# First projection: two slabs multiplied by unscaled x, the norm's factor applied to their results

### Which function is being tuned?

```
h = rms_norm(x, g_pre_mix)        # x * rsqrt(mean(x*x) + eps) * g
z = h @ w_in                      # 20 slabs of 128 columns
q, k, v, zu, zv = split(z)
... gelu(zu), gelu(zv)            # the kernel's slabs 0 to 7
... bias[h, rel] = rel_bias[t5_bucket(rel), h]
```

### Which lines change?

Slabs 0 and 1 are multiplied by g times x without the norm's factor, as the tiles of x arrive. Their sums go to two buffers Z, which are multiplied by the spread factor afterwards and then pass the gelu in place. The column sums of the squares stand inside that pair, the scaled x is then split as before and used for slabs 2 and 3 (again a pair) and all later ones. The bias table is made in three pieces of two matmuls, behind the spread, inside the second pair and behind it; ScalarE copies each out. TAB and HOT move to another region; the loads of the small vectors and of the first slabs come earlier; the turns stand in another order (`TURNED_BEHIND`).

```diff
+    TURNED_BEHIND = {3: (0,), 4: (1, 2), 5: (3, 4), 6: (5,), 7: (6,), 8: (7,)}
...
+        sp.dma_start(vec[:, :], vecs).then_inc(vec_loaded, 16)
+        load(0, 0)
         for k in range(KT_N):
             sp.dma_start(XT[:, k, :], xT_v[:, k, :]).then_inc(tile_loaded[k], 16)
+            if k == 1:
+                load(1, 1)
         sp.dma_start(cst[:, :], consts).then_inc(params_loaded, 16)
...
-        pool.wait_ge(tab_copied, 1)
+        pool.wait_ge(tab_copied, 3)
         pool.dma_start(tab_spill.rearrange("(h n) -> h n", h=HEADS), TAB[0:HEADS, :]).then_inc(tab_stored, 16)
...
+        def table_out(n):
+
+            act.wait_ge(tab_made, n + 1)
+            act.activation(TAB[0:HEADS, n * S:(n + 1) * S], TPf[1][0:HEADS, :], ACT.Copy,
+                           scale=-1.0).then_inc(tab_copied, 1)
...
+        for k in range(KT_N):
+            act.wait_ge(tile_loaded[k], 16)
+            act.activation(XH[:, k, :], XT[:, k, :], ACT.Identity, scale=V("g_pre_mix", k), bias=0.0).then_inc(plain_hi, 1)
+            if k == 1:
+                hi(1, 1, 0)
+            square(k, XT, (tile_loaded[k], 16))
+        act.wait_ge(slab_done, 2)
+        act.activation(Z[0][:, :], Gf[0], ACT.Copy).then_inc(psum_free[0], 1)
+        hi(2, 0, 1)
         norm_root()
-        splits(KT_N, 0)
-        act.wait_ge(params_loaded, 32)
+        act.wait_ge(slab_done, 3)
+        act.activation(Z[1][:, :], Gf[1], ACT.Copy).then_inc(psum_free[1], 1)
+        hi(3, 1, 1)
+        splits(2, 0)
+        table_out(0)
+        splits(4, 0, first=2)
+        table_out(1)
+        splits(2, 0, first=6)
+        table_out(2)
+        act.wait_ge(params_loaded, 16)
+        act.wait_ge(tab_stored, 16)
...
+        for m in range(2):
+            act.wait_ge(plain_split, KT_N + 2)
+            act.activation(Z[m][:, :], Z[m][:, :], ACT.Gelu_apprx_tanh).then_inc(plain_hi, 1)
+        for m in range(2, 8):
+            act.wait_ge(slab_done, m + 2)
+            if m > 3:
+                act.wait_ge(turned, m - 1)
+            act.activation(TT[m % 2][:, :], Gf[m % 2], ACT.Gelu_apprx_tanh).then_inc(psum_free[m % 2], 1)
+            if m == 2:
+                hi(4, 0, 2)
+            else:
+                hi(m + 2, m % 2, m // 2 + 1)
...
+        def table(n):
+
+            pe.wait_ge(hot_loaded, 32)
+            if n:
+                pe.wait_ge(tab_copied, n)
+            for half in range(2):
+                c = 2 * n + half
+                last = pe.matmul(TP[1][0:HEADS, half, :], RB[0:33, :], HOT[0:33, c * HALF:(c + 1) * HALF], start=True, stop=True)
+            last.then_inc(tab_made, 1)
+
+        pe.wait_ge(vec_loaded, 16)
+        for _ in range(8):
+            pe.matmul(TP[1][:, 1, 0:2 * P], vec[:, 0:P], vec[:, 0:2 * P], start=True, stop=True)
+        def first_stat():
+
+            pe.wait_ge(params_loaded, 16)
+            norm_stat(KT_N, SSQ)
+
+        product_pair(IN1, XH, XL, plain_split, 0, between={KT_N: first_stat})
         norm_spread()
-
+        table(0)
+        fill(6, 2)
 
         x1 = lambda m, g, b, h: product(g, b, h, XH, XL)
-        product_pair(IN1, XH, XL, x_split, 0)
...
+        product_pair(IN1 + 2, XH, XL, x_split, 0, between={5: lambda: table(1)})
+        table(2)
...
+        turn(0)
+        for m in range(4, 9):
+            product(IN1 + m, m % 2, m // 2, XH, XL)
+            for n in TURNED_BEHIND[m]:
+                turn(n)
...
+            dve.wait_ge(plain_hi, k + 1)
+            dve.scalar_tensor_tensor(out=XL[:, k, :], in0=XT[:, k, :], scalar=V("g_pre_mix", k), in1=XH[:, k, :].bitcast(F32),
+                                     op0=ALU.mult, op1=ALU.subtract).then_inc(plain_split, 1)
...
+        norm(D, RMS_EPS, first=KT_N, ahead=lambda: lo(2, 0))
+        dve.wait_ge(slab_done, 3)
+        split_norm(lambda k: V("g_pre_mix", k), None, 0, between=lambda: lo(3, 1))
+        for m in range(2):
+            dve.wait_ge(psum_free[m], 2)
+            dve.tensor_tensor(Z[m][:, :], Z[m][:, :], TPf[0], ALU.mult).then_inc(plain_split, 1)
```

More of the change, by code:

```diff
@@ L301, in build @@
     BIAS = [at(f"BIAS{b}", [P, 1920], A_XT + 8192 + 7680 * b) for b in range(2)]
-    TAB = at("TAB", [P, N_TABLE], A_XL + 0)
-    HOT = at("HOT", [P, N_TABLE], A_XL + 4 * N_TABLE)
+    TAB = at("TAB", [P, N_TABLE], A_R + 0)
+    HOT = at("HOT", [P, N_TABLE], A_R + 4 * N_TABLE)
+    Z = [at(f"Z{b}", [P, S], A_R + 8 * N_TABLE + 4096 * b) for b in range(2)]
+    assert 8 * N_TABLE + 8192 <= 32768
     LNG = at("LNG", [P, 2, ATT], A_XT + 23552)
@@ L438, in build @@
     psum_free = [sem(f"psum_free{b}") for b in range(2)]
-    params_loaded, sgu_loaded = sem("params_loaded"), sem("sgu_loaded")
+    params_loaded, sgu_loaded, vec_loaded = sem("params_loaded"), sem("sgu_loaded"), sem("vec_loaded")
     tile_loaded = [sem(f"tile_loaded{k}") for k in range(KT_N)]
@@ L444, in build @@
     x_hi, x_split = sem("x_hi"), sem("x_split")
+    plain_hi, plain_split = sem("plain_hi"), sem("plain_split")
     turned, turn_out = sem("turned"), sem("turn_out")
@@ L678, in load @@
             sp.dma_start(raw[b][:, :], slabs[g, :, :]).then_inc(raw_loaded[b], 16)
+        sp.dma_start(vec[:, :], vecs).then_inc(vec_loaded, 16)
+        load(0, 0)
         for k in range(KT_N):
             sp.dma_start(XT[:, k, :], xT_v[:, k, :]).then_inc(tile_loaded[k], 16)
+            if k == 1:
+                load(1, 1)
         sp.dma_start(cst[:, :], consts).then_inc(params_loaded, 16)
-        load(0, 0)
-        sp.dma_start(vec[:, :], vecs).then_inc(params_loaded, 16)
-        load(1, 1)
         assert IN2 % 2 == 0 and OUT2 % 2 == 1 and BY_UNITS % 2 == 0
@@ L1094, in norm_root, with splits @@
             t_root.inc(act.activation(root[:, :], var[:, :], ACT.Sqrt))
-        def splits(n, dst, bias=None, func=ACT.Identity, scale=None):
-            for k in range(n):
+        def splits(n, dst, bias=None, func=ACT.Identity, scale=None, first=0):
+            for k in range(first, first + n):
                 t_hf.wait(act, 1)
@@ L1101, in splits @@
                                bias=bias(k) if bias else 0.0).then_inc(x_hi, 1)
-        squares(XT, lambda k: (tile_loaded[k], 16))
-        hi(0, 0, 0)
-        hi(1, 1, 0)
-        norm_root()
-        splits(KT_N, 0)
-        act.wait_ge(params_loaded, 32)
+        def table_out(n):
+            act.wait_ge(tab_made, n + 1)
+            act.activation(TAB[0:HEADS, n * S:(n + 1) * S], TPf[1][0:HEADS, :], ACT.Copy,
+                           scale=-1.0).then_inc(tab_copied, 1)
+        act.preload_act_table_set("natural_log_exp_and_others")
+        hi(0, 0, 0)
+        act.wait_ge(vec_loaded, 16)
+        for k in range(KT_N):
[7 more added lines that the diff above has]
+        hi(2, 0, 1)
+        norm_root()
+        act.wait_ge(slab_done, 3)
[9 more added lines that the diff above has]
+        act.wait_ge(tab_stored, 16)
         for q in range(PHASES):
@@ L1126, in to_qk @@
             return body
[L1128 to L1142, removed]
+        for m in range(2):
[10 more added lines that the diff above has]
+                hi(m + 2, m % 2, m // 2 + 1)
         for m in range(4):
             g = IN1 + S_Q1 + m
-            hi_next(g, g % 2, g // 2)
+            if m:
+                hi_next(g, g % 2, g // 2)
             act.wait_ge(slab_done, g + 2)
@@ L1599, in product, with product_pair @@
             last.then_inc(slab_done, 1)
-        def product_pair(g, xh, xl, fresh, base, order=range(KT_N)):
+        def product_pair(g, xh, xl, fresh, base, order=range(KT_N), between={}):
             pe.wait_ge(lo_ready, g + 1)
@@ L1606, in product_pair @@
             for step in range(KT_N + PAIR_LAG):
+                if step in between:
+                    between[step]()
                 if step < KT_N:
@@ L1695, in turn @@
[L1695 to L1699, removed]
+        product_pair(IN1 + 2, XH, XL, x_split, 0, between={5: lambda: table(1)})
+        table(2)
+        def turn(n):
+            b = n % 2
+            if n < 2:
+                pe.wait_ge(plain_hi, KT_N + n + 1)
+                pe.wait_ge(tab_copied, 3)
+            else:
+                pe.wait_ge(psum_free[b], n // 2 + 2)
+                pe.wait_ge(turn_out, n - 1)
+            src = Z[n] if n < 2 else TT[b]
@@ L1700, in turn @@
             for t in range(NT):
-                last = pe.transpose(TP[par][:, t // 4, (t % 4) * P:(t % 4 + 1) * P], TT[b][:, t * P:(t + 1) * P], ident)
+                last = pe.transpose(TP[b][:, t // 4, (t % 4) * P:(t % 4 + 1) * P], src[:, t * P:(t + 1) * P], ident)
             last.then_inc(turned, 1)
[L1704 to L1709, removed]
@@ L1711, in _ @@
-        turn(0, 0, 0, 0)
-        slabs_of(pe, IN1, 2, 3, with_turn(0))
-        slabs_of(pe, IN1, 3, 9, with_turn(0))
+        turn(0)
[3 more added lines that the diff above has]
+                turn(n)
         slabs_of(pe, IN1, 9, 11, x1)
@@ L2211, in norm, with split_norm @@
             t_spread.wait(dve, 1)
```

(22 more changed lines are left out.)

### Where does the old version spend its time?

How to read it: one execution, slowest core, us unless ns; L and a number is a source line. 1 busy time by engine, 2 the same in 40 slices (tenths; PEclk the granted TensorE clock), 3 DMA queues, 4 the chain that set the end, 5 groups by cost and what they waited for, 6 DMA issues and landing times.

```text
span 2635.8 us, 30531 instructions
## 1 busy us (share of the span) xinstructions
PE 2512.9 (95%) x11102; PEld 2018.7 (77%) x11102; DVE 1771.1 (67%) x2665; ACT 1082.7 (41%) x1794; POOL 555.8 (21%) x496
## 2 busy tenths in 40 slices
PE   7999999989999999998999998998999999999995
PEld 5887788867888888887765786675878888888874
DVE  5785587366666766667748988776366665667665
ACT  4111477233333333334325686545143444334441
POOL 0965455011111111111000310211001111111111
PEclk9999999999999999999899999999999999999998
DMA  4643121231111111211410111001211111111111
GB/s 158 214 151 135 47 74 56 76 107 53 51 63 56 49 41 56 61 56 45 147 44 1 45 54 35 5 9 56 76 40 56 46 43 56 57 56 52 49 43 70
DMA packets 61199, 170.73 MB, mean 65 GB/s; under 512 B 8247, under 2 KB 13879, under 8 KB 61015
## 3 DMA queue, kind: packets, MB, share of 16 engines
q1 hardware_dynamic: 49808, 130.49, 15.8%
q0 software_dynamic: 11248, 38.39, 4.1%
HBM read 152.61 MB, written 12.75 MB: 63 GB/s over the span
## 4 chain that ended last, share of the span: by engine, by line
PE 81%; DVE 9%; issue 4%; ACT 4%; DMA 0%; SPq 0%; DVEq 0%; POOL 0%; ACTq 0%; POOLq 0%
PE G L1907 25%; PE TP L1931 21%; PE G L1597 14%; PE G L1617 3%; PE TP L2083 2%; ACT TK L1438 2%; PE G L2001 1%; PE TP L1841 1%; PE G L2017 1%; PE G L1820 1%; PE TP L1641 1%; PE TP L1791 1%; PE TP L1664 1%; PE TP L1846 1%; ACT T L1424 1%
## 5 line engine op out<-in xcount | busy, mean ns | idle before, releaser
L1931 PE MATMUL TP<-UOH,RH 128*128 128x512 f32 x856 | 335.3, 392 | 11.7 <-DVE UOL L2511 6.5
L2464 DVE TENSOR_TENSOR RL<-raw,RH 128x256 fp32r<-128x256 f32 x428 | 190.0, 446 | 229.2 <-ACT RH L1313 229.1
L1313 ACT ACTIVATE RH<-raw 128x256 fp32r<-128x256 f32 x428 | 176.3, 415 | 387.6 <-PE TP L1931 229.6
L1931 PE MATMUL TP<-UOH,RL 128*128 128x512 f32 x856 | 334.3, 390 | 0.0
L1931 PE MATMUL TP<-UOL,RH 128*128 128x512 f32 x856 | 334.2, 390 | 0.0
L1907 PE MATMUL G<-XH,RH 128*128 128x512 f32 x1024 | 317.0, 391 | 12.1 <-DVE XL L2418 8.8
L962 POOL TENSOR_TENSOR WSUM<-raw 128x512 f32<-128x512 f32 x64 | 87.7, 1370 | 1122.3 <-DMA raw<-slabs 1098.8
L1907 PE MATMUL G<-XL,RH 128*128 128x512 f32 x1024 | 315.8, 390 | 0.0
L1907 PE MATMUL G<-XH,RL 128*128 128x512 f32 x1024 | 315.7, 390 | 0.0
L1597 PE MATMUL G<-XH,whi 128*128 128x512 f32 x752 | 238.4, 398 | 1.5 <-ACT T L1424 1.1
L1907 PEld LDWEIGHTS G<-XH,RH 128*128 128x128 f32 x1024 | 191.8, 188 | 55.2 <-DVE XL L2418 9.2
(11 more groups left out here) (345 smaller groups left out, 4507.0 us busy)
## 6 DMA issues: line engine op xcount, KB each, us to landing
raw<-slabs SPq DMA_DIRECT2D x183, 512.0 KB, 3.7
ADA<-ada SPq DMA_DIRECT2D x48, 512.0 KB, 4.5
x_spill<-XT POOLq DMA_DIRECT2D x2, 4096.0 KB, 14.4
BIAS<-tab_spill POOLq DMA_DIRECT2D x8, 960.0 KB, 4.8
XT<-xT SPq DMA_DIRECT2D x8, 512.0 KB, 9.6
XRE<-xT POOLq DMA_DIRECT2D x8, 512.0 KB, 4.1
XRE<-x_spill POOLq DMA_DIRECT2D x8, 512.0 KB, 3.7
XT<-x_spill POOLq DMA_DIRECT2D x1, 4096.0 KB, 14.2
```

The costliest lines, as they stand in the source:

```text
L1313: act.activation(RH[f][:, r % F.ring, :], unit_source(f, unit), ACT.Copy).then_inc(unit_hi[f], 1)
L1931: last = pe.matmul(bank_of(f, pair, q), w[:, sub * P:(sub + 1) * P], x[:, op, sub, :], start=(q in (0, 2, 3) and sub == 0 and at_n == 0), ...
L2464: dve.tensor_tensor(RL[f][:, r % F.ring, :], unit_source(f, unit), RH[f][:, r % F.ring, :].bitcast(F32), ALU.subtract).then_inc(unit_lo[f], 1)
```

### How long did it take before?

| | |
|---|---|
| time, median of 3 | 2638.98 us (2636.99 to 2641.77) |
| the profiled execution: time, span | 2638.6 us, 2635.8 us |
| busy: TensorE, its weight loads | 2512.9 us (95%), 2018.7 us |
| busy: VectorE, ScalarE, GpSimd | 1771.1, 1082.7, 555.8 us |
| chain that ended last | PE 81%, DVE 9%, ACT 4%, issue 4% |

### Did it help?

New time over old: 1.0057, so slower.

The kernel with the change takes 2653.6 us (median of 5 runs, 2651.01 to 2655.94) against 2638.98 us: a ratio of 1.0057, 95% interval 1.0045 to 1.0068, so 14.6 us slower.

What follows compares the result with a forecast made beforehand. TensorE was taken to set the stage's end: 5 to 6 us gained in the pairs, then about 17 us behind ScalarE's queue, leaving the fifth slab about 9 us later; forecast 2648 us, range 2641 to 2655.

Steps and rivals of the forecast that it cites:

- The pair on unscaled x, paced by VectorE at about 2.5 us a tile: Slabs 0 and 1 at the start: eight tiles from about 7.5, ending near 36; second pair's first operand near 43.
- The second pair ends near 69 and the last table piece near 71: Slabs 2 and 3 at about 2.5 us a tile plus table work; 5 to 6 us ahead of the old order.
- Behind the last table piece a row of about 17 us on ScalarE: Before the fifth slab: copy, store, small copies, silu, table load, evictions, rounding, VectorE's split; TensorE has one turn.
- The fifth slab starts near 88: With two turns of about 1 us each still owed, about 9 us later than the old kernel's 81.15.
- Nothing for TensorE's clock: The wait before the fifth slab was counted as idle time only; no term for slower products after it.
- GpSimd's late modulation work: Modulation work waiting for silu starts some 15 us later; GpSimd's idle gaps should take that up.
- The other side: Table and store done before the second pair ends: no wait, 5 to 6 us lead, about 2633 us; faster got 0.12.

### Why was the prediction right, and where its sum was short?

The forecast was slower, 2648 us (range 2641 to 2655); measured were 2653.6. **The main cause is ScalarE's order of work:** the gelus of the first slabs and the rounding of the fifth slab's weights stood behind the last piece of the bias table, its store and the small copies, so that TensorE had one turn to do between 73.83 and 92.29 us. Making the last two table pieces earlier, inside the second pair, takes that queue apart and alone brings the time from 2653.6 to 2638.45 us, level with the 2638.98 of the kernel before (ratio 0.9996, 0.9987 to 1.0006).

How the 15.0 us at the eviction of the fifth slab come about, all from the two traces: up to the end of the last table piece the new kernel is 4.9 us ahead (73.83 plus 1.7 for the two turns that it still owes, against 80.36 with those turns done); 18.5 us pass until the fifth slab, where the old kernel needs 0.8 for one turn, so 17.7 are lost; and that slab takes 13.2 instead of 11.0 us. −4.9 + 17.7 + 2.2 = 15.0.

Point by point:

- *The pair on unscaled x, paced by VectorE at about 2.5 us a tile, fills the hole at the start and ends near 36, and the second pair gets its first operand near 43.* The hole is filled, and the operand came at 44.11. The pace was mis-sized, in both pairs: VectorE took 2.3 to 2.45 us a tile, but a full step of a pair is twelve products, which took TensorE 2.73 us. From the third tile on TensorE itself set the pace, and the first pair ended at 38.5.
- *The second pair ends near 69 and the last table piece near 71.* Short by about 3 us: they ended at 71.95 and 73.83. The later first operand is 1.1 us of that, six full steps at 2.73 instead of 2.5 us are 1.4. The rest is small: ScalarE waited 5.5 us to copy out the table piece inside the pair before it rounded the seventh tile, and VectorE idled 3.7 us behind that, but TensorE waited only 0.37 us for it.
- *Behind the last table piece a row of about 17 us on ScalarE.* Right in kind and nearly in size: the items that it lists add up to 17.7, and the row took 18.5. Its parts count one for one: with only the wait for the store taken out of the row the fifth slab started 3.85 us earlier, with only the small copies taken out 8.6 us earlier (6.0 for the copies, the rest because a gelu table load of 1.28 fell into the store's wait and the weights' split took 1.23 instead of 2.40). The split had been counted with 1.2 us; it took 2.40 beside GpSimd's multiplications. The Trainium skill, PSUM — Partial Sum Buffer, in the section on engine and sequencer instructions, says that ScalarE's queue is strictly first in, first out; the trace agrees, for the weights' rounding needed nothing of the table and still started at 88.76, after it.
- *The fifth slab starts near 88.* It was 92.29: the 3 us of the second pair, and 1.5 us more in the row, most of it the split.
- *Nothing for TensorE's clock.* Here the sum lacked a term. After 13.2 us without work the granted clock was 0.50 (1.2 GHz) and the first products followed each other every 0.43 us instead of 0.23, which made the fifth slab 2.2 us longer. With idle products through the wait the clock stayed at 1.00 and the slab took 11.0 us; the time fell to 2649.11 us. The price did not follow the length of the wait: the slab took 12.4 us with the wait for the store moved away, where TensorE stood still for 9.4 us ahead of the turn, and 13.9 with the small copies moved ahead, where it stood still for 5.9. Why that is so, no run shows.
- *GpSimd's late modulation work is taken up by its idle gaps.* Right, though it began 19 us later (84.72 instead of 65.30) and not 15: with the work as late as that, the distance between the kernels was 15.0 us at the fifth slab and 15.6 at the twentieth.
- *The other side: were the table and its store done before the second pair ends, the wait would vanish and a lead of 5 to 6 us would remain, 2633 us.* Half right. (By the prediction's own 71 and three turns of 1 us the lead would be 7 us; 4.9 were measured at the last table piece, and 6.5 at the end of the second pair with the table made early.) With the table that early TensorE still waited 3.8 us for the fifth slab's weights and paid the slow clock again (granted 0.66 in 77 to 82 us; the slab took 12.6 us), so at the fifth slab's eviction 0.7 us of the lead were left and the time was level. With that slab's weights rounded ahead of the gelus as well, and the store's wait moved away, 2633.26 us were measured, a ratio of 0.9985 (0.9976 to 0.9994) to runs of the kernel before in the same series. So the idea of the change holds a gain of some 4 us (1.6 to 6.3); the order in which it was built turned it into a loss of 14.6.

It was not tried to multiply only the first two slabs by unscaled x and leave the bias table as it was, so what the table in three places costs by itself is known only from the pieces inside the pair, 1.9 us of TensorE each.

### What carries over to other kernels?

When a change moves work to an earlier place, follow the in-order queue of every engine that serves the next stage, not only the engine that gains: one wait placed ahead of unrelated work holds all that stands behind it, and its cost is the sum of the row, read item by item from the timeline. Put the operands of the next stage (rounded weights, freed accumulators) ahead of side work such as tables and small copies, and count what an idle TensorE costs twice: the idle time, and the slower products behind it.

### What did the runs show of the hardware?

The weights' split on VectorE, a subtraction of two tensors of 128x1024, took 1.23 us when it ran alone or began first, and 2.40 us when GpSimd was in the middle of a two-tensor multiplication. GpSimd in the kernel after:

```profile
89.26 4.73 POOL L829 TENSOR_TENSOR ADA<-ADA,silc 128x1024 f32<-128x1024 f32 x2
```

VectorE's row starts at 89.84 and ends at 92.24. One such multiplication alone takes 1.89 us, so GpSimd's first ended near 91.15, and VectorE's end lies 1.1 us behind that, about its duration alone: the two seem to have taken turns, not shared. GpSimd's two took 4.73 instead of 3.78. The Trainium skill, GPSIMD Engine Reference, section Specifications, says that the two engines share their memory interfaces and that VectorE's instructions with two inputs there contend; the trace agrees, with these numbers. With the small copies moved ahead the order was the other way round: VectorE's split took 1.23 us and GpSimd's addition that began 0.1 us after it 2.24 instead of 1.27:

```profile
82.50 2.24 POOL L836 TENSOR_TENSOR ADA<-ADA 128x512 f32<-128x512 f32 x1
```
